# Attention scores as three products of rounded parts and remainders, with the softmax pipeline of full tiles re-ordered

## The diff under test

The queries and keys of full tiles are split as the rest of the kernel splits its factors. ACT rounds the three key tiles (latent and cached part each) and the queries of 128 by 128 (`keys_hi`, `query_hi`), DVE subtracts (`keys_lo`, `query_lo`), the remainder being written over the value itself. All keys and the first three queries are split between the two last tiles of the projection, the other 13 queries of a layer one at a time inside the loop. `scores` of a full tile then issues 12 float32r matmuls where it issued 4 float32 ones; the context tile's are as they were.

The order is changed as well: on DVE `maxima(g)` goes ahead of `normalise(g - 1)`, and `early_lo` to the end of the round; on PE and ACT turns and weighing come one turn later. The rounded keys and queries lie partly in `ST`, the recurrence's states, so DVE clears one block of it again once in a layer.

```diff
+        def q_at(i, u):
+            return 4 * i + (0, 1, 2, 2, 3, 3)[u]
+        def q_made(g):
+            i, u = divmod(g, NS)
+            k = {0: 4 * i + 3, 1: 4 * i + 4, 3: 4 * i + 5, 5: 4 * i + 6}.get(u)
+            return k if k is not None and k < N_Q else None
...
-                    for m in range(2):
-                        pe.matmul(pair(m)[:, 0:TS], ZT[r[m], q, ti], ZT[r[m], k, 0:TS], start=True, stop=True)
-                    for m in range(2):
-                        pe.matmul(pair(m)[:, TS:TS + PAST], ZT[r[m], q, ti], KTC[r[m], kc, :], start=True, stop=True).then_inc(s_full, 1)
+                    n = q_at(i, u)
+                    if g == 0:
+                        pe.wait_ge(k_lo, l * 6 + 6)
+                    pe.wait_ge(q_lo, l * N_Q + (n + 1))
+                    q_hi_part, q_lo_part = Q_HI[n % 3], ZT_R[:, q, ti]
+                    for part, out in ((0, slice(0, TS)), (1, slice(TS, TS + PAST))):
+                        hi_part, lo_part = K_HI[kc][part], K_LO[kc][part]
+                        for first, (qp, kp) in zip((True, False, None), ((q_hi_part, hi_part), (q_hi_part, lo_part), (q_lo_part, hi_part))):
+                            for m in range(2):
+                                ins = pe.matmul(pair(m)[:, out], qp[r[m]], kp[r[m]], start=first is True, stop=first is None)
+                                if first is None and part == 1:
+                                    ins.then_inc(s_full, 1)
...
                 for g in range(NG + 3):
                     if g < NG:
                         scores(g)
-                    turn(g - 2, 1)
+                    turn(g - 3, 1)
+                    gate_fill(g, 0)
+                    turn(g - 2, 0)
                     weigh(g - 3)
-                    gate_fill(g, 0)
-                    turn(g - 1, 0)
                     gate_fill(g, 1)
...
+                def keys_hi():
+                    act.wait_ge(params_in, (l + 1) * N_PARAM)
+                    for n in range(3):
+                        for part in range(2):
...
+                            act.activation(out, raw_part, ACT.Copy).then_inc(k_hi, 1)
+                def query_hi(k):
+                    i, t = divmod(k, 4)
+                    act.activation(Q_HI[k % 3], ZT[:, Q_TILES[t], i * P:(i + 1) * P], ACT.Copy).then_inc(q_hi, 1)
...
                         if c == NC_Z - 1 and n == 0:
                             decay_in(0)
+                            keys_hi()
+                            for k in range(3):
+                                query_hi(k)
...
-                    keep_turned(g - 2, 1)
+                    keep_turned(g - 3, 1)
                     if g < NG:
                         exponentials(g)
-                    keep_turned(g - 1, 0)
+                    keep_turned(g - 2, 0)
+                    if q_made(g) is not None:
+                        query_hi(q_made(g))
...
+                        if c == NC_Z - 1 and n == 0:
+                            keys_lo()
+                            for k in range(3):
+                                query_lo(k)
...
+                    if g > NS and g % NS == 3:
+                        outputs(g // NS - 1, 1)
+                    if g < NG:
+                        maxima(g)
+                    if g:
+                        normalise(g - 1)
+                    if g % NS == 5:
+                        outputs(g // NS, 0)
+                    if g and q_made(g - 1) is not None:
+                        query_lo(q_made(g - 1))
                     while early < N_EARLY and 2 * early - 1 <= halves_before(g - 1):
                         early_lo(early)
                         early += 1
-                    if g % NS == 5:
-                        outputs(g // NS, 0)
-                    if g > NS and g % NS == 3:
-                        outputs(g // NS - 1, 1)
-                    if g:
-                        normalise(g - 1)
-                    if g < NG:
-                        maxima(g)
...
                 def states(x, d):
                     v.wait_ge(ds_full, l * 6 + (2 * x + d + 1))
+                    if x + d == 0:
+                        step.mark(nv.memset(ST[:, 0, :, NT - 1, :], 0.0))
```

More of the change, by code:

```diff
@@ L424, in build @@
         W_FIRST = W_EARLY, BIG_R[:, 4608:4864]
+        K_TILE = (AK, CK, CK + 1)
+        K_HI = [(WHI_R[:, 3072:3584], WHI_R[:, 3584:3840]), (BIG_R[:, 4608:5120], WHI_R[:, 3840:4096]),
+                tuple(ST_R[:].rearrange("p (d x n) -> p d x n", d=2, x=3)[:, 0, x, 64:320] for x in (slice(0, 2), 2))]
+        K_LO = [(ZT_R[:, t, 0:TS], CACHE_R[:, PAST * n:PAST * n + PAST]) for n, t in enumerate(K_TILE)]
+        K_RAW = [(ZT[:, t, 0:TS], KTC[:, n, :]) for n, t in enumerate(K_TILE)]
+        Q_TILES = (AQ, AQ + 1, CQ, CQ + 1)
+        Q_HI = [ST_R[:, 960 + 320 * b:960 + 320 * b + P] for b in range(3)]
+        N_Q = 4 * (NT - 1)
+        def q_at(i, u):
[4 more added lines that the diff above has]
+            return k if k is not None and k < N_Q else None
         MIX_AT = NG - 2
@@ L451, in build @@
         al_full, al_lin, al_log, al_cut, al_ready = (sem(f"al_{n}") for n in ("full", "lin", "log", "cut", "ready"))
-        s_full, nmax_ready, p_ready, normed_p, pt_full, pt_kept, pv_done, o_taken = (
-            sem(n) for n in ("s_full", "nmax_ready", "p_ready", "normed_p", "pt_full", "pt_kept", "pv_done", "o_taken"))
+        k_hi, k_lo, q_hi, q_lo, s_full, nmax_ready, p_ready, normed_p, pt_full, pt_kept, pv_done, o_taken = (
+            sem(n) for n in ("k_hi", "k_lo", "q_hi", "q_lo", "s_full", "nmax_ready", "p_ready", "normed_p", "pt_full", "pt_kept", "pv_done", "o_taken"))
         csq_ready, cms_ready, crstd_ready, yc_done = (sem(n) for n in ("csq_ready", "cms_ready", "crstd_ready", "yc_done"))
@@ L1479, in decay_in @@
                     act.activation(SQ[d], pair(2)[:, 0:T], ACT.Abs, bias=COLS[:, C_AB + d:C_AB + d + 1]).then_inc(al_lin, 1)
+                def keys_hi():
+                    act.wait_ge(params_in, (l + 1) * N_PARAM)
+                    for n in range(3):
+                        for part in range(2):
+                            out, raw_part = K_HI[n][part], K_RAW[n][part]
+                            if n == 2 and part == 0:
+                                raw_part = raw_part.rearrange("p (x n) -> p x n", n=PAST)
+                            act.activation(out, raw_part, ACT.Copy).then_inc(k_hi, 1)
+                def query_hi(k):
+                    i, t = divmod(k, 4)
+                    act.activation(Q_HI[k % 3], ZT[:, Q_TILES[t], i * P:(i + 1) * P], ACT.Copy).then_inc(q_hi, 1)
                 def head_inv_root(i):
@@ L2101, in head_rotary, with keys_lo, query_lo @@
                     nv.tensor_tensor(ZT[:, t, 0:TS], TMP[0][:, 0:TS], TMP[1][:, 0:TS], ALU.add).then_inc(qk_done, 1)
+                def keys_lo():
+                    for n in range(3):
+                        for part in range(2):
+                            rest, value, hi_part = K_LO[n][part], K_RAW[n][part], K_HI[n][part]
+                            if n == 2 and part == 0:
+                                rest, value = (x.rearrange("p (x n) -> p x n", n=PAST) for x in (rest, value))
+                            v.wait_ge(k_hi, l * 6 + (2 * n + part + 1))
+                            nv.tensor_tensor(rest, value, as_f32(hi_part), ALU.subtract).then_inc(k_lo, 1)
+                def query_lo(k):
+                    i, t = divmod(k, 4)
+                    at = slice(i * P, (i + 1) * P)
+                    v.wait_ge(q_hi, l * N_Q + (k + 1))
+                    nv.tensor_tensor(ZT_R[:, Q_TILES[t], at], ZT[:, Q_TILES[t], at], as_f32(Q_HI[k % 3]), ALU.subtract).then_inc(q_lo, 1)
                 sig = 0
```

## The computation

```python
def block(qblk):                                   # 128 queries at a time
    s = jnp.einsum('bqgrd,bkgd->bgrqk', qblk.astype(jnp.float32), kf) * scale
    p = jax.nn.softmax(s, axis=-1)
    return jnp.einsum('bgrqk,bkgv->bqgrv', p, vf)
```

## Baseline

| | us |
|---|---|
| median of 3 runs (lowest to highest) | 2473.71 (2473.59 to 2474.51) |
| the profiled execution: time | 2473.59 |
| the profiled execution: span of its instructions | 2471.8 |
| attention of layer 0, first score to last gate product's wait | 282.4 to 428.8 |
| attention of layer 1 | 1491.1 to 1637.5 |

### Profiler output for the unedited kernel

The page is one execution under the profiler, slowest core; times in us unless marked ns, Lnnn a source line. Parts: engine busy times, 40 slices in busy tenths (PEclk is TensorE's granted clock), DMA queues, the critical chain, the costliest instruction groups (busy, mean ns, idle before and its releaser), DMA issues. The chain is left out here.

```text
span 2471.8 us, 49604 instructions
## 1 busy us (share of the span) xinstructions
PE 2369.9 (96%) x21594; PEld 2209.5 (89%) x21594; DVE 1489.5 (60%) x2274; ACT 1014.9 (41%) x1408; POOL 305.6 (12%) x203
## 2 busy tenths in 40 slices
PE   5999899999999999999989998999999999999998
PEld 4999777889999899999989996788899989999998
DVE  4134476986744788883241436777775658888621
ACT  4245465322252555551143536642212545555410
POOL 0000000000000545530000000000000006555000
PEclk8999999999999999999999999999999999999999
DMA  8555111222246223333244331121222633332321
GB/s 276 186 169 172 51 33 46 59 54 54 60 144 186 79 81 87 86 105 91 75 145 128 119 104 38 33 69 44 55 66 83 207 104 86 86 86 75 103 81 66
DMA packets 326509, 239.32 MB, mean 97 GB/s; under 512 B 18272, under 2 KB 317344, under 8 KB 325024
## 3 DMA queue, kind: packets, MB, share of 16 engines
q1 hardware_dynamic: 317584, 211.32, 29.3%
q10 hardware_dynamic: 8720, 24.99, 2.9%
HBM read 220.68 MB, written 15.60 MB: 96 GB/s over the span
## 5 line engine op out<-in xcount | busy, mean ns | idle before, releaser
L791 PE MATMUL PS<-HH_split,WHI_split 128*128 128x320 f32 x1952 | 616.5, 316 | 12.0 <-DVE HL_split L2017 10.4
L793 PE MATMUL PS<-HH_split,RING_split 128*128 128x320 f32 x1920 | 594.6, 310 | 0.0
L792 PE MATMUL PS<-HL_split,WHI_split 128*128 128x320 f32 x1760 | 545.9, 310 | 0.0
L791 PEld LDWEIGHTS PS<-HH_split,WHI_split 128*128 128x128 f32 x1952 | 368.3, 189 | 24.3 <-issue 13.2
L2042 DVE TENSOR_TENSOR RING_split<-RING,WHI_split 128x1024 fp32r<-128x1024 f32 (+2 forms) x154 | 222.7, 1448 | 270.1 <-ACT WHI_split L1710 183.2
L793 PEld LDWEIGHTS PS<-HH_split,RING_split 128*128 128x128 f32 x1920 | 361.8, 188 | 0.0
L792 PEld LDWEIGHTS PS<-HL_split,WHI_split 128*128 128x128 f32 x1760 | 332.6, 189 | 0.3
L792 PE MATMUL PS<-ZT_split,WHI_split 128*128 128x320 f32 x1032 | 320.5, 311 | 0.0
L741 POOL TENSOR_TENSOR BIG<-HH_split,HL_split 128x640 f32<-128x640 f32 x8 | 14.3, 1824 | 1760.1 <-DVE HL_split L2014 1760.1
L2049 DVE TENSOR_TENSOR RING_split<-RING,WHI_split 128x1024 fp32r<-128x1024 f32 x52 | 62.2, 1223 | 226.3 <-ACT WHI_split L1408 225.9
L792 PEld LDWEIGHTS PS<-ZT_split,WHI_split 128*128 128x128 f32 x1032 | 195.4, 189 | 0.0
(11 more groups left out here) (321 smaller groups left out, 5493.8 us busy)
## 6 DMA issues: line engine op xcount, KB each, us to landing
RING<-in_w_in SPq DMA_DIRECT2D x96, 512.0 KB, 4.0
RING<-in_w_up SPq DMA_DIRECT2D x88, 512.0 KB, 5.0
RING<-in_w_ada SPq DMA_DIRECT2D x80, 512.0 KB, 6.1
RING<-in_w_down SPq DMA_DIRECT2D x32, 384.0 KB, 3.6
RING<-in_w_in SPq DMA_DIRECT2D x40, 256.0 KB, 3.3
RING<-in_w_down SPq DMA_DIRECT2D x32, 320.0 KB, 4.0
RING<-in_w_out SPq DMA_DIRECT2D x16, 512.0 KB, 4.8
ZT<-in_w_ada SPq DMA_DIRECT2D x8, 1024.0 KB, 9.3
```

What stands on the lines that cost most here:

```text
L791: release(pe.matmul(out, w_hi, hi[:, a:b], start=begin, stop=False), fresh and a == 0)
L792: pe.matmul(out, w_hi, lo[:, a:b], start=False, stop=False)
L793: ins = pe.matmul(out, w_lo, hi[:, a:b], start=False, stop=end)
```

## Measured

New time over old: 1.003, so close to no change.

The changed kernel takes 2481.84 us in the median of six runs (2478.27 to 2485.35), beside 2474.61 us (2473.59 to 2475.31) for six runs of the kernel before: a ratio of 1.003, 95% interval 1.0021 to 1.004. It is slower by 7.2 us, with 2478.0 forecast and a range of 2461 to 2491. The profiled execution took 2479.89, with a span of 2478.1 (before: 2473.59 and 2471.8).

The account below looks back on a forecast made before the run. A steady tile was taken as set by the sum of PE's own pieces plus short waits. Per layer 2.4 - 1.3 + 1.4 + 0.1 = +2.6, about +5 for two, taken as +4 on 2473.6: 2478 us, range 2461 to 2491.

Parts of the forecast that it names:

- a turn pair in u3, u4: Two turns on PE with no fill or one group between; the second waits for ACT's copy, 1.87 us turn to turn.
- units u0 to u5: The six units of a steady attention tile, each the larger of its loop and PE's pieces; sum 31.0 us against 30.2.
- The shorter products: Scores on PE: both maps' float32r products run side by side, 1.24 us a unit instead of 1.49.
- Rival 2: Scores on PE: the maps' float32r products don't run side by side, scores 2.29 us, total 2528 (half-way 2507); chance 0.12.
- The later turns: Turns on PE share one PSUM place; the new order gives each tile two pairs of 1.87 us.
- Rival 1: PE's waits in u3 and u4 don't arise because ACT's copy comes early enough: 2462 us; chance 0.16.
- The earlier maxima: On DVE, `maxima` ahead of `normalise` takes `normalise` out of the loop that releases the next scores, leaving 4.26 us.
- The loop of 4.26: From scores (1.24) through maxima and exponentials back to PE, 4.26 us; sets units u1 and u5.
- The splitting: Roundings on ACT (3.5 to 4 us) and remainders on DVE (about 4) sit in existing waits: price nothing.
- The context tile: It takes over one full turn (0.6), and its own turn pairs wait for copies (0.8): together +1.4 us, an estimate.
- Rival 3: PE's clock stays low longer in the first tile, 3 to 4 us a layer: 2485 us; chance 0.10.
- I take +4: Total change taken: about +5 us for two layers with scores of 1.24, 3.4 less with 1.17.

Follow-up runs that it names:

- Experiment 2: The kernel before with only the new orders of PE, ACT and DVE, keeping its float32 scores: 2488.9 us, ratio 1.006.
- experiment 5: The changed kernel with 2 and 3 gate groups put between the two turns of u3 and u4, none behind their weighing: 2461.14 us, ratio 0.9946.
- experiment 6: The changed kernel with a tile's 16 gate groups spread by each unit's slack, two inside each turn pair of u3 and u4: 2454.75 us, ratio 0.992.
- experiment 1: The changed kernel with the orders of PE, ACT and DVE put back, keeping the split scores: 2464.55 us, ratio 0.9962.
- experiment 4: The changed kernel with DVE's old order alone, `normalise` ahead of `maxima` again: 2483.11 us, ratio 1.0037.
- experiment 3: The kernel of experiment 1 with scores computed by float32 products, all splitting work still done: 2475.9 us, ratio 1.0004.

## Afterwards

### Why the prediction was right

The forecast stood on a sum of eight tiles' units, and the trace bears it out unit by unit.

| step | forecast | measured |
|---|---|---|
| scores of a unit | 1.24 | 1.24 to 1.25 |
| a turn pair in u3, u4 | 1.87 | 1.87, 1.87 |
| units u0 to u5 | 4.56, 4.26, 5.06, 6.43, 6.43, 4.26 | 4.59, 4.27, 5.06, 6.42, 6.42, 4.26 |
| a steady tile | 31.0 | 31.0 |
| unit 1 of layer 0 starts | 287.7 | 287.6 |
| first tile, against before | -1.3 | -1.4 |
| context tile | +1.4 | +1.4 |
| attention, a layer | +2.6 | +2.3 and +2.4 |

**The shorter products.** The bound of 0.21 + 3 x 0.226 + 3 x 0.12 held: the steps are 0.23 and 0.11 to 0.13 apart. Rival 2 fell with it. So did the rule quoted from the Trainium skill ("TensorE: Matmul & The Clock Gate", packing small matmuls), that a weight load overlaps running matmuls only when its row group differs. Each step loads weights into the rows that the one before it uses, and PEld's row shows such a load under way (359.25, for 0.19) while the product of 359.14 runs for 0.49 on the same rows:

```profile
359.25 0.19 PEld L1031 LDWEIGHTS PS<-ZT_split,ST_split 32*128 32x128 f32 x2
```

Only the first step is longer, 0.34 to the next where the others of 512 columns are 0.23. The same section also lets a load run ahead when it goes to a background weight buffer, which would agree with the trace; no run here shows whether that is the way.

**The later turns.** Rival 1 fell: each pair waits for the copy, as the earlier trace rows had it. Experiment 2 shows the loss without the shorter scores, and experiments 5 and 6 that it is the missing fill: with two groups in it the pair is as long as with none, and with its pairs filled the new order has steady tiles as short as the old one's (28.1 and 28.2).

**The earlier maxima.** The loop of 4.26 came out, but the reason given for it did not: u5 takes 4.26 and u1 4.33 with the maxima behind `normalise` too (experiments 1 and 4), so `normalise` was hardly in that loop, and the old kernel's 4.51 less the scores' 0.25 is the 4.26. The rows that the loop was added up from already had no `normalise` between the scores and the maxima; so the number was right, and the credit that it gave to DVE's new order was not. The first tile is as worked out: experiment 4 puts the maxima back and gets its later start back.

**The splitting.** Hidden, as the earlier trace rows promised and experiment 3 shows, with 292.89 us of attention against 292.83. DVE's clearing was put below 0.2 and takes 0.22.

**The context tile.** Its +1.4 came out as a whole. It was an estimate, and its parts were not taken apart: PE's waits for copies in it are 0.5 in all, where 0.8 was put for them.

**Rival 3.** It fell. The clock is low in the first tile, but only for some 3.4 us from 287.4 on (0.50 in the window of 287.4 to 290.8 above), less than the 6.8 or so in the kernel before. The 1.0 that the sum had for it is in unit 1, which takes 5.24 where the loop is 4.26.

**What was mis-sized.** The step "I take +4": the sum itself was +5.2, and what was taken off it was for scores of 1.17, which measured 1.24 to 1.25. Attention came out at +4.7, and the medians at +7.2. The term that the sum didn't have is the half-clock stretches outside attention. In the profiled pair they account for the remaining 1.6 us. That they also make up the 2.5 us between 4.7 and the difference of medians is argued only: after's six runs go from 2478.27 at a mean granted clock of 0.990 to 2485.35 at 0.986. Why one execution has a stretch that another lacks stays open.

### What to carry to other kernels

When an order is changed in a loop whose results go through one shared place, list for every round what stands between two users of that place; if that is nothing, the whole hand-over to the other engine and back is idle time (here 1.87 us, of which a turn's 0.63 is work), and two entries of a fill table decide 17 to 20 us (experiment 5). Work out each round as the larger of its loop and its sum, and then move filler from the rounds that are set by their sum to those that wait. A shorter product gains in every round whose limit it is part of: here the scores stand in the loop and in the sum, and in the new order all six units gained 0.24 or 0.25 by them (experiment 2 against the changed kernel); in the old order u0 gained nothing (4.74 both times). Test a change made of several edits edit by edit, and add the parts up: here +16.8, -12.2 and 0 of attention stood behind +4.7, while the medians' +14, -11 and 0 don't make +7.

### What the runs showed that was not expected

PE's granted clock falls to 0.5 (1.2 GHz) on stretches that differ from run to run of one program: the kernel before has one near 1117 us that the changed kernel lacks, the changed kernel one near 509. In experiment 3 it fell at 262.8, with PE busy for 61.65 of the 62.7 us before, as much as in the kernel before, where it did not fall. In the profiled pair such a stretch moved the time by 0.4 to 2.4 us, and over the ten profiled executions the time outside attention goes with their sum (table above). Runs of the changed kernel spread over 7 us (2478.27 to 2485.35), so a difference of medians below that is read better from the units in the trace. What decides how much half clock an execution gets stays open.
